# A mixture-of-experts pass as a fixed run of 36 blocks, four of them on weights loaded once for two

**Profiler page.** The page is one execution under the profiler, slowest core; times in us unless marked ns, Lnnn a source line. Parts: engine busy times, 40 slices in busy tenths (PEclk is TensorE's granted clock), DMA queues, the critical chain, the costliest instruction groups (busy, mean ns, idle before and its releaser), DMA issues.

```text
span 1689.6 us, 22906 instructions
## 1 busy us (share of the span) xinstructions
PE 1491.0 (88%) x9072; PEld 878.6 (52%) x9072; DVE 407.7 (24%) x822; ACT 280.3 (17%) x572; POOL 207.6 (12%) x407
## 2 busy tenths in 40 slices
PE   7899999999988878878799999999999878788785
PEld 6556555465444444444476666556554444444442
DVE  5445544241000000000343535324100000000003
ACT  2222222211110010000132322120111100000011
POOL 2000000012121111111100000001121111111111
PEclk9999999999999999999999999999999999999998
DMA  8331330379999999999755124036999999999994
GB/s 250 103 112 38 106 168 0 142 282 421 425 425 425 425 427 425 426 426 425 282 175 173 39 80 193 32 154 272 425 425 422 427 425 425 427 426 426 426 400 168
DMA packets 99582, 493.07 MB, mean 292 GB/s; under 512 B 13120, under 2 KB 62352, under 8 KB 73024
## 3 DMA queue, kind: packets, MB, share of 16 engines
q1 hardware_dynamic: 85040, 461.91, 67.0%
q0 software_dynamic: 11200, 16.87, 2.8%
q10 hardware_dynamic: 3280, 13.43, 2.2%
HBM read 487.73 MB, written 31.98 MB: 308 GB/s over the span
## 4 chain that ended last, share of the span: by engine, by line
PE 54%; DMA 39%; DVE 3%; issue 1%; ACT 1%; SPq 1%; ACTq 0%; POOL 0%; POOLq 0%; DVEq 0%
DMA att<-in_moe_w_gate 20%; DMA up_w<-in_moe_w_up 18%; PE banks L1628 12%; PE banks L1281 12%; PE banks L1287 7%; PE banks L1415 6%; PE banks L1644 4%; PE banks L1375 1%; PE banks L1503 1%; PE banks L1527 1%; PE banks L1395 1%; PE banks L1515 1%; PE banks L1323 1%; DMA y<-headw 1%; PE banks L1275 1%
## 5 line engine op out<-in xcount | busy, mean ns | idle before, releaser
L1111 DVE TENSOR_TENSOR headw<-headw,banks 128x256 f32<-128x256 f32 x66 | 27.8, 421 | 860.1 <-PE banks L1628 860.1
L1628 PE MATMUL banks<-gate_w,headw 128*64 128x256 f32 x1440 | 172.3, 390 | 38.2 <-DMA gate_w<-in_moe_w_gate 36.6
L1628 PE MATMUL banks<-up_w,headw 128*64 128x256 f32 x1440 | 172.3, 390 | 29.8 <-DMA up_w<-in_moe_w_up 29.8
L1281 PE MATMUL banks<-RA,headw 128*128 128x512 f32 x448 | 197.7, 597 | 0.0
L1644 PE MATMUL banks<-down_w,headw 128*64 128x512 f32 x720 | 164.4, 597 | 28.8 <-ACT headw L723 28.8
L1628 PEld LDWEIGHTS banks<-gate_w,headw 128*64 128x64 f32 x1440 | 107.2, 135 | 117.8 <-issue 44.1
L573 POOL DMA_INDIRECT y<-headw x66 | 67.2, 1019 | 747.3 <-ACT headw L730 733.7
L1628 PEld LDWEIGHTS banks<-up_w,headw 128*64 128x64 f32 x1440 | 100.5, 135 | 99.1 <-DMA up_w<-in_moe_w_up 44.1
L1281 PEld LDWEIGHTS banks<-RA,headw 128*128 128x128 f32 x448 | 83.5, 190 | 106.7 <-issue 105.9
L1287 PE MATMUL banks<-headw,RA 128*128 128x128 f32 x960 | 115.5, 279 | 0.0
L1415 PE MATMUL banks<-down_w,RB 128*128 128x512 f32 x256 | 113.1, 596 | 2.6 <-issue 1.1
(11 more groups left out here) (215 smaller groups left out, 1362.6 us busy)
## 6 DMA issues: line engine op xcount, KB each, us to landing
gate_w<-in_moe_w_gate SPq DMA_DIRECT2D x45, 2048.0 KB, 42.1
up_w<-in_moe_w_up SPq DMA_DIRECT2D x45, 2048.0 KB, 42.3
down_w<-in_moe_w_down SPq DMA_DIRECT2D x45, 2048.0 KB, 42.4
att<-in_moe_w_gate SPq DMA_DIRECT2D x21, 2048.0 KB, 42.0
RB<-in_moe_w_up SPq DMA_DIRECT2D x21, 2048.0 KB, 42.3
RA<-in_moe_w_down SPq DMA_DIRECT2D x21, 2048.0 KB, 42.4
headw<-in_a_w_qkv SPq DMA_DIRECT2D x24, 512.0 KB, 6.7
headw<-in_b_w_qkv SPq DMA_DIRECT2D x21, 512.0 KB, 6.1
```

The costliest lines, as they stand in the source:

```text
L1111: eng.tensor_tensor(hh[b], sg[b], bank(4 + b, FF // 2), ALU.mult).then_inc(S.hh, 1)
L1281: last = eng.matmul(dst, w[:, k, :], xT[n][:, k, :], start=(k == 0), stop=(k == KT - 1))
L1628: last = eng.matmul(banks[CAP * hf:CAP * hf + CAP, m + b, 0:256], xgT[b][:, k % 4, k // 4, :], w[:, k, :].rearrange("p (j h q) -> p j h q" ...
```

**Old kernel.**

| | us |
|---|---|
| median of 3 runs | 1691.27 |
| lowest, highest | 1691.24, 1691.48 |
| profiled execution, own time | 1691.41 |
| its span in the trace | 1689.6 |
| TensorE matmul busy | 1491.0 (88%) |
| VectorE, ScalarE, GpSimd busy | 407.7, 280.3, 207.6 |
| gate, up, down loads | 66 each, 2 MB each |
| bytes moved by DMA | 493.07 MB |

**Task.**

```python
def expert_block(args):
    xb, e, gb = args
    hid = jax.nn.silu(xb @ w_gate[e]) * (xb @ w_up[e])        # 1024 -> 512, twice
    return ((hid @ w_down[e]).astype(jnp.float32) * gb[:, None]).astype(xb.dtype)
...
y_rows = lax.map(expert_block, (x_rows, block_expert, row_gate.reshape(n_blocks, MOE_BLOCK)))
out = jax.ops.segment_sum(y_rows.reshape(n_rows, D), row_tok, num_segments=T + 1)[:T]
```

**Patch.** Each pass becomes a fixed run of four laps of nine blocks. In a lap the fifth place is served twice, the second time without a load. Up to four experts with one surplus block, which are not among the first four experts, are moved into those four places; other experts close up, and an index table on chip tells the loads which expert comes next. Experts that this doesn't cover still get surplus blocks behind the run. Gate and up weights have rings of four buffers, down weights a ring of two, with the down load of a place issued behind the gate and up loads of the place two further. A token's place in its block is dealt in steps of four partitions rather than counted up. The core of the diff:

```diff
 TOPK = 2
 CAP = 64
 NOV = 16 if CAP == 64 else 32
-NBLK = E + NOV + 4
-COLS = 4 + 68
-MAIN = E // 2
-LAPS = E // 6
+STATIC = 4
+TWICE = 4
+MAIN = E + TWICE
+NBLK = MAIN + NOV + 4
+COLS = 4 + 68 + CAP + 2 * E
+LAPS, LAP = 4, 9
+PLACE = (0, 1, 2, 3, 4, 4, 5, 6, 7)
+SIDE = (0, 1, 0, 1, 0, 0, 1, 0, 1)
+NTH = (0, 0, 1, 1, 2, 3, 2, 4, 3)
+BACK = (2, 2, 2, 2, 2, 1, 3, 2, 2)
+AHEAD = (2, 2, 2, 3, 1, 2, 2, 2, 2)
+PER_SIDE = (5, 4)
+MAIN_SIDE = (20, 16)
 YROWS = SEQ * TOPK * 2
 FAR = 1.0e6
...
-    cols[:, 4:] = np.arange(COLS - 4)
+    cols[:, 4:72] = np.arange(68)
+    n = np.arange(CAP)
+    cols[:, 72:72 + CAP] = n % 4 * 16 + n // 4
+    cols[:, 72 + CAP:72 + CAP + E] = np.arange(E) >= STATIC
+    cols[:, 72 + CAP + E:] = E - np.arange(E)
...
+Step = namedtuple("Step", "n side back nth w ws d ds col again")
+
+
+def step_of(it, c):
+
+    it, c = it + c // LAP, c % LAP
+    s, k = SIDE[c], PLACE[c]
+    again = c == LAP - 4
+    if again:
+        col = it + TWICE
+    elif k == TWICE:
+        col = it * -1 + (TWICE - 1)
+    else:
+        col = it * 7 + (k - (k > TWICE) + 2 * TWICE)
+    return Step(it * LAP + c, s, BACK[c], it * PER_SIDE[s] + NTH[c], k % 4, it * 2 + k // 4, k % 2, it * 4 + k // 2, col, again)
...
-        weights = [(gate_w[b][:, :, :], up_w[b][:, :, :], down_w[b][:, :, :]) for b in range(2)]
-        weights.append((wide(att[:, 4096:8192]), wide(RB[:, :]), tall(RA[:, :])))
+        gates_w = [gate_w[0][:, :, :], gate_w[1][:, :, :], wide(att[:, 4096:8192]), wide(RA[:, :])]
+        ups_w = [up_w[0][:, :, :], up_w[1][:, :, :], wide(RB[:, :]), wide(att[:, 0:4096])]
...
-                self.wg, self.wu, self.wd = some("wg", 3), some("wu", 3), some("wd", 3)
+                self.wg, self.wu, self.wd = some("wg", 4), some("wu", 4), some("wd", 2)
...
+            def gate(S, e, slot, free=None):
+                if free is not None:
+                    eng.wait_ge(S.gate, free)
+                to = gates_w[slot].rearrange("p k n -> p (k n)")
+                eng.dma_start(to, expert(wg_dram, S.l, e)).then_inc(S.wg[slot], 16)
...
+            def expert_at(it, k):
+
+                if isinstance(it, int) and it * 8 + k < STATIC:
+                    return k
+                p = it * -1 + (E - 1) if k == TWICE else it * 7 + (k - (k > TWICE))
+                return eng.value_load(invI[0:1, bass.ds(p - STATIC, 1)], min_val=0, max_val=E - 1)
+
+            def place_weights(S, it, k):
+
+                e = expert_at(it, k)
+                gate(S, e, k % 4, it * LAP + (k - 3))
+                up(S, e, k % 4, it * LAP + (k - 3))
+                place_down(S, it + (k - 2) // 8, (k - 2) % 8)
+
+            def place_down(S, it, k):
+                e = expert_at(it, k)
+                down(S, e, k % 2, it * LAP + (k - (k < 6)))
...
                 eng.wait_ge(r_lg, NT * (l + 1))
-                up(S, 2, 0, 2)
+                up(S, 2, 2)
                 eng.wait_ge(xn_out, 64 * (l + 1))
-                down(S, 2, 0, 2)
-                for c in range(3, 6):
-                    whole(S, c, 0, c)
+                gate(S, 3, 3)
+                n_over = count_over(eng, l)
+                up(S, 3, 3)
+                for k in range(STATIC, 8):
+                    place_weights(S, 0, k)
                 with eng.Fori(1, LAPS) as it:
-                    for c in range(6):
-                        whole(S, it * 6 + c, it, c)
-                n_over = count_over(eng, l)
-                for c in range(2):
-                    whole(S, LAPS * 6 + c, LAPS, c)
-
-                if l == 1:
-                    eng.wait_ge(r_pos, l + 1)
-                    eng.dma_start(gfinal, I["norm_final"].partition_broadcast(P)).then_inc(gfinal_in, 16)
+                    for k in range(8):
+                        place_weights(S, it, k)
+                for k in range(6, 8):
+                    place_down(S, LAPS - 1, k)
+
                 def extra(it, c):
-                    e = eng.value_load(bexpI[0:1, bass.ds(it * 6 + c - E, 1)], min_val=0, max_val=E - 1)
-                    whole(S, e, it, c)
+                    e = eng.value_load(bexpI[0:1, bass.ds(it * 4 + c, 1)], min_val=0, max_val=E - 1)
+                    gate(S, e, c, it * 4 + (c + MAIN - 3))
+                    up(S, e, c, it * 4 + (c + MAIN - 3))
+                    down(S, e, c % 2, it * 4 + (c + MAIN - 1))
                 overflow(eng, n_over, extra, lambda: but_last(eng, l))
...
+            def one_block(S, st, to):
+                b = st.side
+                if not fresh(st):
+                    wait(S.ysc[b], st.nth * 16)
+                own.done(eng.tensor_copy(yidx[b], rowI[:, 1, bass.ds(st.col, 1)]))
+                eng.tensor_copy(ygate[b], rgate[:, bass.ds(st.col, 1)]).then_inc(S.meta, 1)
+                wait(S.xt, st.n + 1)
+                gather(S, to)
+                if isinstance(st.n, int) and st.n == 0:
                     wait(y_zero, 16 * (S.l + 1))
-                wait(S.ysb, it * 6 + c + 1)
+                wait(S.ysb, st.n + 1)
                 eng.indirect_dma_start(out=y_dram[S.l][:, :],
                                        out_offset=bass.IndirectOffsetOnAxis(ap=yidx[b], axis=0),
...
-                for b in range(2):
-                    gather(S, b, b)
-                for c in range(6):
-                    one_block(S, 0, c)
+                for c in range(2):
+                    gather(S, step_of(0, c))
+                for c in range(LAP):
+                    one_block(S, step_of(0, c), step_of(0, c + AHEAD[c]))
+                n_over = count_over(eng, S.l)
                 with eng.Fori(1, LAPS) as it:
-                    own.enter(it, 1, 12)
-                    for c in range(6):
-                        one_block(S, it, c)
+                    own.enter(it, 1, 2 * LAP)
+                    for c in range(LAP):
+                        if c == LAP - 1:
+                            wait(r_sel, S.l + 1)
+                        one_block(S, step_of(it, c), step_of(it, c + AHEAD[c]))
                 own.leave(LAPS - 1)
-                n_over = count_over(eng, S.l)
...
-                step(eng.tensor_tensor_scan(ovi, nb, zero, 0.0, ALU.add, ALU.add))
+                step(eng.scalar_tensor_tensor(out=once, in0=nb, scalar=1.0, in1=movable, op0=ALU.is_equal, op1=ALU.mult))
                 own.done(eng.tensor_scalar(qq, qq, -MAGIC, None, ALU.add))
-                step(eng.tensor_tensor(ovx, ovi, nb, ALU.subtract))
-                own.done(eng.tensor_tensor(prod.rearrange(every), M.rearrange(every),
-                                           ovx.unsqueeze(1).to_broadcast([P, 2 * NT, E]), ALU.mult))
+                step(eng.tensor_tensor_scan(oncei, once, zero, 0.0, ALU.add, ALU.add))
                 own.done(eng.tensor_scalar(big, qq, 1.0, None, ALU.min))
-                own.done(eng.scalar_tensor_tensor(out=past, in0=qq, scalar=float(E - 1), in1=eF, op0=ALU.add, op1=ALU.subtract))
-                step(eng.scalar_tensor_tensor(out=pos, in0=qq, scalar=float(-CAP), in1=R2, op0=ALU.mult, op1=ALU.add))
-                step(eng.tensor_reduce(B2.rearrange("p k i -> p (k i)"), prod.rearrange(every), AX, ALU.add))
-
-                step(eng.tensor_tensor(blk, B2, past, ALU.add))
-                step(eng.tensor_tensor(blk, blk, big, ALU.mult))
-                step(eng.tensor_tensor(blk, blk, eF, ALU.add))
...
+                step(eng.tensor_tensor(prod2, M.rearrange(every).unsqueeze(2).to_broadcast([P, 2 * NT, 2, E]),
+                                       V2.unsqueeze(1).to_broadcast([P, 2 * NT, 2, E]), ALU.mult))
+                step(eng.tensor_reduce(AB, prod2, AX, ALU.add))
+
+                kept, other = (AB[:, :, i].rearrange("p (k i) -> p k i", k=TOPK) for i in range(2))
+                own.done(eng.tensor_tensor(past, past, kept, ALU.add))
+                step(eng.tensor_tensor(blk, other, big, ALU.mult))
+                step(eng.tensor_tensor(blk, blk, past, ALU.add))
 
...
-                                      iota[:, 0:CAP].unsqueeze(1).unsqueeze(1).to_broadcast([P, NT, 2, CAP]),
+                                      spread.unsqueeze(1).unsqueeze(1).to_broadcast([P, NT, 2, CAP]),
                                       pos[:, k, :].unsqueeze(2).unsqueeze(3).to_broadcast([P, NT, 2, CAP]),
...
+            def experts(l):
+
+                n = E - STATIC
+                step(eng.tensor_tensor(which, place.unsqueeze(1).to_broadcast([P, n, E]),
+                                       iota[:, STATIC:E].unsqueeze(2).to_broadcast([P, n, E]), ALU.is_equal))
+                step(eng.tensor_tensor(which, which, iota[:, 0:E].unsqueeze(1).to_broadcast([P, n, E]), ALU.mult))
+                step(eng.tensor_reduce(inv, which, AX, ALU.add))
+                eng.tensor_copy(invI, inv).then_inc(r_be, 1)
...
-            def one_block(S, it, c):
-                b = c % 2
-                eng.wait_ge(S.xgT[b], it * 3 + c // 2 + 1)
-                if not early(it, c, 2):
```

(143 more changed lines are left out.)

155 lines of the change are left out of this document (78 added, 77 removed).

**Estimate beforehand.** The prediction took the weight stream to bound both expert passes. It summed -30 (spared loads), +50 (late tail), +5 (routing, late gather) and -19 (even dealing) to +6, 1697 us, range 1672 to 1722.

**After the run.** The edit cost 2.2% of the run time.

The changed kernel takes 1728.15 us in the median (1724.12 to 1731.9), against 1691.26 us before: a ratio of 1.0219 with a 95% interval of 1.0199 to 1.0240. It is 37 us slower, where 1697 us was forecast.

The account below looks back on a forecast made before the run.

Parts of the forecast that it names:

- The side: The whole kernel's direction: slower than before, given a chance of 0.52, against faster 0.36 and same 0.12.
- The second pass spares two experts' loads, -30 us: Second expert pass: it loads 32 experts instead of 34 if two surplus blocks belong to two movable experts, about -30 us.
- Down weights two experts late and a repeat in the last lap leave work behind the stream, +50 us: End of each pass: last but one block ends +15 us from the stream's end, before -10; +25 us each, +50.
- five transfers: End of a pass: expert 28 can't be finished until five transfers, 25.6 us, before the stream's end; four blocks then remain.
- the earlier repeats would be hidden: Laps of both passes: nine blocks cost the engine 112 us against 123 us of transfers, so repeats are mostly hidden.
- Longer routing and the late gather, +5 us: Longer routing chain, and late gather of the repeated block sharing its side's buffer with the block before: perhaps 5 us added.
- Dealing the rows evenly, -19 us: Row transfers: even dealing saves around 2% of a block, 0.3 us in each of about 62, -19 us.
- The uneven end of the stream: Near the stream's end the transfer engines run dry unevenly, falling to 4 and 5 tenths; read as rows sitting on some.
- the share of the unbalanced bytes: Gathers and scatters, the transfers dealing should even out, taken as 3.8% of the time in the steady stretch.
- The sum: Whole kernel: -30 + 50 + 5 - 19 = +6 us, giving 1697 us.

**Why the prediction was wrong.**

The forecast was 1697 us with a range of 1672 to 1722; measured were 1728. The side was right and the size was not. The main cause of the loss is that each pass ends on tensor engine work that no transfer hides any more: repeats and late down weights together cost 42 us in the two passes, and the late gather of the repeated blocks' rows, which stalls the same work, 23.6 more. Two spared expert loads gave 29 us back in the second pass, and against them stand three costs, told apart by runs that took them away one after the other (the size of a step depends on the order; a pass is measured from its first down step to that of its last block but one):

| taken away from the changed kernel (1728.2 us) | time, us | step |
|---|---|---|
| late gather of the repeated block's rows | 1704.5 | -23.6 |
| the repeated blocks too | 1684.3 | -20.3 |
| the late order of the last four down loads too | 1662.5 | -21.7 |

What is left is 29 us faster than the kernel before, where the spared loads and the dealt places together should give some 38, so about 9 us of added cost are still in it. The two experts' second blocks are not computed in it, nor in the run above it.

Point by point:

- **The second pass spares two experts' loads, -30 us.** Right. The change made the first pass 33.4 us longer and the second 4.4 us: 29 us apart, for the two experts' loads.
- **Down weights two experts late and a repeat in the last lap leave work behind the stream, +50 us.** Right in its mechanism and near in size: with the gather mended, the first pass took 459.3 us against 431.6 in the kernel before with nothing but dealt places, 27.7 us longer where 25 were forecast. Removing the repeats and then the late order took 20.3 + 21.7 = 42 us of this away in the two passes. The trace has the last awaited down weight at 799.95 us and three blocks of 12.45 us from there to the last block but one. The forecast had five transfers run on behind that weight; in the changed kernel three did, and the last two waited for their buffers, issued at 824 and 837 us. They delayed no one, so the tail came out the same. That the earlier repeats would be hidden was only partly right: with the last lap's repeat alone gone the kernel took 1700.6 us, with all of them gone 1684.3.
- **Longer routing and the late gather, +5 us.** This is the step that failed most: the forecast put the two at "perhaps 5" with no working. Gathering the repeat's rows one block sooner, and nothing else, gained 23.6 us. The repeated block shares its row buffer with the block before it, so its gather was issued only behind the scatter of the block ahead of the two, and landed about 5 us after the tensor engine had come to turn the rows. In the last lap nothing hides that wait, and it is dear beyond its own length: in the first pass the block ahead of the repeat waited 4.89 us, and its down step then took 6.24 us instead of 3.65. In the earlier laps it held the stream back a little: 418 to 421 GB/s, against 424 to 426 with the early gather.
- **Dealing the rows evenly, -19 us.** The sign was right, the size half: this is the second step that failed. Dealt places alone in the kernel before gained 9 us, ratio 0.9949 [0.9930, 0.9968]. Between the 13th and the 29th block of the first pass it took 0.16 us off a block (15.43 to 15.27), where 0.3 were forecast. The uneven end of the stream was a good sign to read; the share of the unbalanced bytes was overrated. The Trainium skill, DMA: Bandwidth & Descriptors, section The descriptor swizzle, has each transfer engine write four neighbouring partitions and four more 32 further on, in a transfer to 128 partitions. If the gathers here are split the same way, which no run shows, rows counted up from partition 0 are uneven only in what is over a multiple of 32, and rows dealt in steps of four partitions are even to within one. The traces agree in kind only: the busy tenths at the end of the stream fell over some 12 us with counted places and over about 4 with dealt ones.
- **The sum.** Step by step in the medians: dealing alone -9 us, the rest of the change with the early gather +22.6 (1682.0 to 1704.5), the late gather +23.6: 37 us. The middle step is the tail less the spared loads: in the traces the first pass grew by 27.7 us in it and the second shrank by 4.0. The longer routing doesn't show as a missing cost. Its chain grew by about 4.5 us ahead of each pass (15.9 to 20.4 us in the first, from the rank matmuls to the first gate step), yet outside the two passes the changed kernel spent no more than before, 5 us less in the profiled executions; the routing was not tried alone. The 9 us of added cost that are left when gather, repeats and late order are gone seem to lie inside the passes for the most part: without them the first pass still took 436.3 us against 431.6 with dealt places alone.

The range was too narrow because two small terms, +5 and -19, were guesses with no worst case asked of either; both erred the same way.

What stays open: how much of the gather's cost is the wait and how much the lower clock behind it, as no run changed one without the other; and which part of the last 9 us comes from the late order of the laps before, from the smaller ring of down weights, or from the lower clock.

**What to carry to other kernels.**

Where a stream of loads bounds a pass, look at its last transfers: what is awaited last, and how many blocks are left behind it, is paid in full, while the same work early in the pass mostly hides: here a repeat in the last lap cost 13.8 us in each pass with its stall, an earlier one 2.7. So load the last pieces in the order of use, even if the steady state needs another order, and put no repeat of work near the end; with the loads of one lap reordered 16 to 22 us of the two passes came back. And a block that shares a buffer with its neighbour needs its gather issued the moment the buffer is read, not behind the scatter of another block's results.

**What the runs showed of the hardware.**

The granted clock of TensorE seems to depend on how waiting is spread, not only on how much there is. The views by window (busy us of each engine, then PEclk, DMA share, GB/s) of the same stretch of the first pass, first of the kernel before, where a block waits some 3 us in three parts of about 1 us, then of the kernel without repeats, where the waiting comes in single waits of 3 to 4 us at the down step. In the view of the waits from 500 to 780 us they are 54.6 us in all before and 38.7 us there, so there is less waiting and yet a lower clock (two kernels are compared here; no run changed the spread of the waits alone):

```profile
560.00:640.00 80.00, 64.53 (x448) 35.31 (x444) 6.67 (x12) 7.59 (x16) 12.43 (x25) 1.00 1.01 425
```

```profile
560.00:640.00 80.00, 71.68 (x480) 39.68 (x478) 5.57 (x10) 8.86 (x18) 14.64 (x30) 0.91 1.01 426
```

The clock is 1.00 of full speed (2.4 GHz) throughout the first and 0.91 in the mean in the second, whose down steps take up to 6.47 us instead of 3.65 after a wait, partly at the lower level of 1.2 GHz. The Trainium skill, TensorE: Matmul & The Clock Gate, section What's actually happening, says that the clock has two levels and falls to the lower one after idling. The traces agree that it falls: the slow down steps stand behind waits of 3.09 and 3.80 us, the one of 3.65 us behind a wait of 0.46; the mean of a stretch can't show that there are no levels between. In this stretch the lower clock doesn't show in the stream, which moved 426 GB/s against 425. In the last lap of the changed kernel, from 784 to 812 us, the clock was 0.71. An estimate of the cost there is 5 us, from two down steps of 6.34 and 6.24 us instead of 3.65:

```profile
784.00:812.00 28.00, 21.67 (x107) 10.17 (x109) 1.11 (x2) 1.60 (x4) 2.48 (x5) 0.71 1.01 428
```

Also unexpected: an unevenness between transfer engines worth 9 us is not to be seen in the mean rate, which was 426 GB/s with counted and with dealt places alike.
